# Gate and up products of a two-layer block as seven half-size products, with the weight sums on VectorE and Pool

### What does this kernel compute?

```python
def second_block(...):
    for l in range(DEPTH_2):        # 2 layers
        ...
        h = h + mix @ w_out[l]
        hn = rms_norm_2(h, ffn_norm[l])
        gu = hn @ w_gate_up[l]      # (512 x 1024) @ (1024 x 5632)
        h = h + (jax.nn.silu(gu[..., :D_FF]) * gu[..., D_FF:]) @ w_down[l]
    return rms_norm_2(h, final_norm)
```

### What was edited?

The 1024 x 256 weight piece of a block is taken as a 2x2 arrangement (two halves of K, gate and up), `h` as another (two halves of K, tokens 0 to 255 and 256 to 511), and the four quarter results come from seven half-size products p1 to p7 in place of eight (the Winograd form). Each product is 4 x 3 matmuls of 256 columns.

- Operands on the weight side: gate tile (p1, p2), three sums made in place over the raw tiles by VectorE (`sum_s3`, `sum_s2`, `sum_s4`), one by Pool (`sum_s1`, which waits for the previous block's last product p5); they are split like the tiles.
- Operands on the token side: sums of the normalized rows (`make_sums`), made once a layer on VectorE; 14 groups of 4 transposes in place of 8.
- Results: ScalarE keeps a copy of p1 (`keep`), VectorE joins the products to gate and up in four operations (`join`), ScalarE takes silu, and Pool multiplies (`gate_f`).
- `f` is stored raw, and its high and low parts are made over the space of the operands during and after the last block, so the down product takes its first half's tiles in the order `FIRST_DOWN`. The signs come out reversed, and `k.x` is updated by a subtraction.

```diff
-def ffn_tiles(w_out, w_gate_up, w_down):
-    halves = lambda w, order: [(w[2 * r * P:(2 * r + 2) * P, c * T:(c + 1) * T], T) for c in range(2) for r in order]
-    gates = [(w_gate_up[:, lo + m * P:lo + (m + 1) * P], P) for m in range(DFF // P) for lo in (0, DFF)]
-    return halves(w_out, MIX_ORDER) + gates + halves(w_down, range(DFF // P // 2))
+FIRST_DOWN = (4, 5, 6, 7, 2, 8, 9, 3, 0, 1, 10)
+F_ORDER = [2 * r + q for r in FIRST_DOWN for q in range(2)]
+def gate_tiles(w_gate_up):
+    return [w_gate_up[:, lo + m * P:lo + (m + 1) * P] for m in range(DFF // P) for lo in (0, DFF)]
+def ffn_tiles(w_out, first_gate, w_down):
+    halves = lambda w, c, order: [(w[2 * r * P:(2 * r + 2) * P, c * T:(c + 1) * T], T) for r in order]
+    out = [x for c in range(2) for x in halves(w_out, c, MIX_ORDER)]
+    return out + [(first_gate, P)] + halves(w_down, 0, FIRST_DOWN) + halves(w_down, 1, range(DFF // P // 2))
+class GateWeights:
+    RAW = 4
...
+        order = [("p1", 0), ("p2", 0), ("p7", 0), ("p6", 0), ("p3", 0), ("p4", 0), ("p1", 1), ("p5", 0)]
+        for u in range(1, units):
+            order += [(n, u + (n == "p1")) for n in ("p7", "p6", "p3", "p2", "p1", "p4", "p5") if u + (n == "p1") < units]
+        self.order, self.done = order, {x: i + 1 for i, x in enumerate(order)}
...
+    def load(self, sp, g):
+        u = g // 2
+        if g == 1:
+            sp.wait_ge(self.W.split_done, 7)
+        elif g == 2:
+            sp.wait_ge(self.W.split_done, 8)
+        elif g == 3:
+            sp.wait_ge(self.W.used, 8)
+        else:
+            sp.wait_ge((self.q1_split, self.q3_split)[g % 2], u - 1)
+        dst = self.raw[g % self.RAW][:].rearrange("p (k n) -> p k n", n=P)
+        sp.dma_start(dst, self.tiles[g].rearrange("(k p) n -> p k n", p=P)).then_inc(self.loaded[g % self.RAW], 16)
+    def sum_s3(self, v, u):
+        g, up = self.both_raw(u)
+        self.wait_loaded(v, 2 * u + 1)
+        if u == 0:
+            v.wait_ge(self.W.split_done, 9)
+        else:
+            v.wait_ge(self.g_split, u)
+        v.tensor_tensor(g[:, 0:T], g[:, 0:T], up[:, 0:T], ALU.add).then_inc(self.s3_ready, 1)
+    def sum_s1(self, p, u):
+        up = self.both_raw(u)[1]
+        p.wait_ge(self.s3_ready, u + 1)
+        p.tensor_tensor(up[:, 0:T], up[:, 0:T], up[:, T:], ALU.add).then_inc(self.s1_ready, 1)
+    def sum_s2(self, v, u):
+        g, up = self.both_raw(u)
+        if u > 0:
+            self.wait_used(v, "p6", u - 1)
+        v.drain()
+        v.tensor_tensor(self.s2_sum(u)[:], g[:, 0:T], up[:, T:], ALU.add).then_inc(self.s2_ready, 1)
+    def sum_s4(self, v, u):
+        g = self.both_raw(u)[0]
+        v.wait_ge(self.s2_ready, u + 1)
+        v.tensor_tensor(g[:, T:], g[:, T:], self.s2_sum(u)[:], ALU.add).then_inc(self.s4_ready, 1)
+    def g_hi(self, a, u):
+        self.wait_loaded(a, 2 * u)
+        if u == 1:
+            a.wait_ge(self.W.used, 8)
+        else:
+            self.wait_used(a, "p2", u - 2)
+        a.activation(self.g_slots[u % 2][0][:], self.both_raw(u)[0][:], ACT.Copy).then_inc(self.g_cast, 1)
+    def g_lo(self, v, u):
+        hi, lo = self.g_slots[u % 2]
+        v.wait_ge(self.g_cast, u)
+        v.tensor_tensor(lo[:], self.both_raw(u)[0][:], hi[:].bitcast(F32), ALU.subtract).then_inc(self.g_split, 1)
+    def q1_hi(self, a, u):
+        a.wait_ge(self.s4_ready, u + 1)
+        if u == 0:
+            a.wait_ge(self.W.used, 7)
+        else:
+            self.wait_used(a, "p3", u - 1)
+        a.activation(self.q1[0][:], self.both_raw(u)[0][:], ACT.Copy).then_inc(self.q1_cast, 1)
+    def q1_lo(self, v, u):
+        v.wait_ge(self.q1_cast, u + 1)
+        v.tensor_tensor(self.q1[1][:], self.both_raw(u)[0][:], self.q1[0][:].bitcast(F32), ALU.subtract).then_inc(self.q1_split, 1)
+    def q3_hi(self, a, u):
+        a.wait_ge(self.s1_ready, u + 1)
+        if u == 0:
+            a.wait_ge(self.W.used, 8)
+        else:
+            self.wait_used(a, "p5", u - 1)
+        a.activation(self.q3[0][:], self.both_raw(u)[1][:], ACT.Copy).then_inc(self.q3_cast, 1)
+    def q3_lo(self, v, u):
+        v.wait_ge(self.q3_cast, u + 1)
+        v.tensor_tensor(self.q3[1][:], self.both_raw(u)[1][:], self.q3[0][:].bitcast(F32), ALU.subtract).then_inc(self.q3_split, 1)
+    def s2_hi(self, a, u):
+        a.wait_ge(self.s2_ready, u + 1)
+        if u == 0:
+            a.wait_ge(self.W.used, 8)
+        a.activation(self.s2[0][:], self.s2_sum(u)[:], ACT.Copy).then_inc(self.s2_cast, 1)
+    def s2_lo(self, v, u):
+        v.wait_ge(self.s2_cast, u + 1)
+        v.wait_ge(self.s4_ready, u + 1)
+        v.tensor_tensor(self.s2[1][:], self.s2_sum(u)[:], self.s2[0][:].bitcast(F32), ALU.subtract).then_inc(self.s2_split, 1)
...
+        PLACE = {"p1": (0, 0), "p5": (0, 256), "p2": (1, 0), "p6": (1, 256), "p3": (2, 0), "p4": (2, 256), "p7": (3, 0)}
+        TURNED = ("p1", "p2", "p1", "p2", "p7", "p7", "p6", "p6", "p3", "p3", "p4", "p4", "p5", "p5")
+        def before_group(g):
+            if g < 4:
+                return xs[:, g // 2, (g % 2) * T:(g % 2 + 1) * T]
+            n, s = TURNED[g], g % 2
+            if n == "p3":
+                return xs[:, 2 + s, T:]
+            lo = {"p5": 0, "p7": T, "p6": 2 * T, "p4": 3 * T}[n]
+            return sums[s][:, lo:lo + T]
+        def make_sums(eng, s):
+            quarters, out = xs[:].rearrange("p t (b n) -> p (t b) n", n=T), sums[s]
+            taken = xs[:, 2 + s, 0:T].rearrange("p (a n) -> p a n", a=1).broadcast_to([P, 2, T])
+            eng.tensor_tensor(out[:, 0:2 * T].rearrange("p (a n) -> p a n", a=2), quarters[:, 2 * s:2 * s + 6:5, :], taken, ALU.subtract)
+            eng.drain()
+            eng.scalar_tensor_tensor(out[:, 2 * T:3 * T], out[:, 0:T], -1.0, xs[:, 2 + s, T:], ALU.mult, ALU.subtract)
+            eng.drain()
+            eng.scalar_tensor_tensor(out[:, 3 * T:], out[:, 2 * T:3 * T], -1.0, xs[:, s, T:], ALU.mult, ALU.subtract).then_inc(sums_ready[s], 1)
+        def wait_place(eng, i):
+            if i in (6, 7):
+                eng.wait_ge(G.q3_split, BLOCKS)
+            else:
+                G.wait_used(eng, ("p5", "p5", "p6", None, "p1", "p1", "p7", "p7", "p2", "p2", "p2")[i // 2], BLOCKS - 1)
+                if i >= 20:
+                    eng.wait_ge(joined, BLOCKS)
...
-                for m in range(BLOCKS):
-                    for j in range(2):
-                        n = GU + 2 * m + j
-                        W.wait(pe, n)
-                        if m >= 2:
-                            pe.wait_ge((sig_ready, f_ready)[j], m - 1)
-                        for q in range(KD):
-                            ins = mm3(pe, bk[4 + 2 * j + m % 2][:], W.tile(n, q), both(h, q), q == 0, q == KD - 1)
-                        ins.then_inc(W.used, 1)
-                for r in range(DR):
-                    pe.wait_ge(f_lo, 2 * r + 2)
-                    rows(DOWN + r, 0, r, DR - 1, fT, r)
-                pe.wait_ge(f_ready, BLOCKS)
+                        turn_middle(2 * t - 4)
+                        turn_middle(2 * t - 3)
+                def gate_product(n, u):
+                    bank, col = PLACE[n]
+                    out = bk[4 * (u % 2) + bank][:, col:col + 2 * P]
+                    G.wait_operand(pe, n, u)
+                    if n == "p5":
+                        pe.wait_ge(kept, u + 1)
+                    elif u >= 2:
+                        pe.wait_ge(joined, u - 1)
+                    hi, lo = G.operand(n, u)
+                    for q in range(4):
+                        at_q = slice(q * P, (q + 1) * P)
+                        ins = mm3(pe, out, (hi[:, at_q], lo[:, at_q]), both(hc[n], q), q == 0, q == 3)
+                    ins.then_inc(G.used, 1)
+                pe.wait_ge(x_added, 4)
+                for n, u in G.order:
+                    if u == 0 and n == "p7":
+                        for g in range(4, 8):
+                            turn_middle(g)
+                    elif u == 0 and n in ("p6", "p3", "p4"):
+                        for g in {"p6": (8, 9), "p3": (10, 11), "p4": (12, 13)}[n]:
+                            turn_middle(g)
+                    if (n, u) == ("p1", 1):
+                        pe.wait_ge(h_lo, 14)
+                    if u == 0:
+                        pe.wait_ge(h_lo, {"p1": 3, "p2": 4, "p7": 6, "p6": 8, "p3": 10, "p4": 12, "p5": 14}[n])
+                    gate_product(n, u)
+                    if (n, u) == ("p2", 0):
+                        pe.drain().then_inc(W.used, 1)
+                pe.wait_ge(joined, BLOCKS - 1)
+                for i, r in enumerate(FIRST_DOWN):
+                    pe.wait_ge(f_lo, 2 * i + 2)
+                    rows(DOWN + i, 0, i, DR - 1, fT, r)
+                pe.wait_ge(joined, BLOCKS)
...
+                def keep(u):
+                    G.wait_used(a, "p1", u)
+                    if u >= 2:
+                        a.wait_ge(joined, u - 1)
```

(158 more changed lines are left out.)

139 lines of the change are left out of this document (98 added, 41 removed).

### What does the profiler show before the change?

The page is one execution under the profiler, slowest core; times in us unless marked ns, Lnnn a source line. Parts: engine busy times, 40 slices in busy tenths (PEclk is TensorE's granted clock), DMA queues, the critical chain, the costliest instruction groups (busy, mean ns, idle before and its releaser), DMA issues. The chain is left out here.

```text
span 3437.1 us, 44411 instructions
## 1 busy us (share of the span) xinstructions
PE 3069.4 (89%) x17561; PEld 2178.1 (63%) x17561; DVE 1387.9 (40%) x2258; ACT 1115.5 (32%) x1938; POOL 250.7 (7%) x278
## 2 busy tenths in 40 slices
PE   7999999999698878887887698889999998889999
PEld 5777888878533333333333485868888775778887
DVE  6872566663430000000000467553332467553332
ACT  4672666762200000000000435432222336332222
POOL 0000332210000000000000000300000000300000
PEclk9999999999899999999999799999999998999999
DMA  5322222234699999999998520023333320023332
GB/s 135 89 76 80 74 68 68 74 91 136 251 379 429 429 429 429 430 429 429 429 429 357 157 74 13 6 93 98 96 95 104 94 57 1 20 92 96 98 98 92
DMA packets 361295, 612.37 MB, mean 178 GB/s; under 512 B 73952, under 2 KB 308224, under 8 KB 336384
## 3 DMA queue, kind: packets, MB, share of 16 engines
q1 hardware_dynamic: 351152, 598.72, 47.3%
q0 software_dynamic: 9216, 8.42, 0.7%
q10 hardware_dynamic: 720, 2.36, 0.2%
HBM read 605.23 MB, written 23.07 MB: 183 GB/s over the span
## 5 line engine op out<-in xcount | busy, mean ns | idle before, releaser
L268 ACT ACTIVATE f_hi<-f_raw 128x1024 fp32r<-128x1024 f32 x148 | 156.6, 1059 | 516.2 <-PE ff_bk L328 516.0
L1888 PE MATMUL ex_up<-ex_W,ex_XT 128*64 128x512 f32 x1024 | 249.9, 644 | 76.2 <-DMA ex_W<-in_w_expert_up_dram 76.2
L1888 PE MATMUL ex_gp<-ex_W,ex_XT 128*64 128x512 f32 x1024 | 241.3, 625 | 59.2 <-DMA ex_W<-in_w_expert_gate_dram 57.8
L326 PE MATMUL ff_bk<-h_b_hi,f_hi 128*128 128x512 f32 x704 | 276.1, 392 | 2.8 <-DVE h_b_lo L3860 2.8
L327 PE MATMUL ff_bk<-h_b_lo,f_hi 128*128 128x512 f32 x704 | 275.5, 391 | 0.0
L328 PE MATMUL ff_bk<-h_b_hi,f_lo 128*128 128x512 f32 x704 | 275.3, 391 | 0.0
L277 DVE TENSOR_TENSOR f_lo<-f_raw,f_hi 128x1024 fp32r<-128x1024 f32 x148 | 180.5, 1223 | 208.4 <-ACT f_hi L268 208.0
L1917 PE MATMUL ex_yp<-ex_W,ex_hT 128*64 128x512 f32 x1024 | 228.5, 598 | 34.3 <-DMA ex_W<-in_w_expert_down_dram 21.8
L1931 DVE TENSOR_TENSOR ex_hid<-ex_sg,ex_up 128x512 f32<-128x512 f32 x32 | 22.0, 688 | 580.7 <-PE ex_up L1888 580.7
L1888 PEld LDWEIGHTS ex_up<-ex_W,ex_XT 128*64 128x64 f32 x1024 | 89.6, 147 | 235.7 <-issue 235.7
L1888 PEld LDWEIGHTS ex_gp<-ex_W,ex_XT 128*64 128x64 f32 x1024 | 88.0, 144 | 211.3 <-issue 209.5
(11 more groups left out here) (612 smaller groups left out, 6305.8 us busy)
## 6 DMA issues: line engine op xcount, KB each, us to landing
ex_W<-in_w_expert_up_dram SPq DMA_DIRECT2D x64, 2048.0 KB, 37.6
ex_W<-in_w_expert_down_dram SPq DMA_DIRECT2D x64, 2048.0 KB, 38.4
ex_W<-in_w_expert_gate_dram SPq DMA_DIRECT2D x64, 2048.0 KB, 37.6
b_raw<-in_w_in_dram SPq DMA_DIRECT2D x88, 512.0 KB, 3.8
f_raw<-in_w_gate_up_dram SPq DMA_DIRECT2D x88, 512.0 KB, 3.7
f_raw<-in_w_down_dram SPq DMA_DIRECT2D x44, 512.0 KB, 3.5
m_raw<-in_w_in_dram SPq DMA_DIRECT2D x20, 512.0 KB, 4.1
m_early<-in_w_in_dram SPq DMA_DIRECT2D x20, 512.0 KB, 4.0
```

The lines of the kernel that those rows point to most:

```text
L268: a.activation(self.hi[n % self.SLOTS][:, to], self.raw[n % self.RAW][:, at], ACT.Copy).then_inc(self.cast, 1)
L326: pe.matmul(out, a[0], b[0], start=first, stop=False)
L1888: ins = pe.matmul(ps[part[e], :], XT[b][:, q, part[e]], row_view(slots[e], KD)[:, q, :], start=(q == 0), stop=(q == KD - 1))
```

### What were the times without the change?

| | before |
|---|---|
| median of 3 runs | 3445.44 us |
| the profiled execution's own time | 3438.87 us |
| its span | 3437.1 us |
| TensorE matmul (PE) busy | 3069.4 us, 89% |
| TensorE weight load (PEld) busy | 2178.1 us, 63% |
| VectorE (DVE) busy | 1387.9 us, 40% |
| ScalarE (ACT) busy | 1115.5 us, 32% |
| GpSimd (POOL) busy | 250.7 us, 7% |
| matmuls of the gate and up products | 3 lines x 704, mean 391 to 392 ns |

### What was expected?

TensorE, busy all 190 of 190 us, was taken as the bound. Cheaper blocks give 42 us, 33 remain with Pool slowing VectorE, less 4 at the edges: 29 us, so 3416 us, range 3397 to 3446.

### Did it help?

Run time went down by 1.1%.

| | before | after |
|---|---|---|
| median | 3444.74 us (4 runs, 3439.52 to 3446.58) | 3407.23 us (4 runs, 3400.27 to 3409.45) |
| ratio after / before | | 0.9892, 95% interval 0.9876 to 0.9908 |
| span of the profiled execution | 3437.1 us | 3405.6 us |
| TensorE matmuls, VectorE, Pool busy | 3069.4, 1387.9, 250.7 us | 3033.0, 1649.8, 366.2 us |

The kernel became 37.5 us faster. The line that answers the earlier trace rows is the windows view of the changed kernel: length, then busy (instructions) of PE, PEld, DVE, ACT, POOL, then granted clock, DMA share, GB/s. The first window lies in the second layer, the second in the first layer.

The account below looks back on a forecast made before the run.

Parts of the forecast that it names:

- TensorE sets the time in these blocks: Gate and up products of the second block's two layers: TensorE was busy all 190 of 190 us, VectorE 65.4.
- A 256-column matmul costs 0.1178 us, more than half of a 512-column one: Gate and up products: 84 such matmuls make a block 9.9 us, 0.96 less; 44 blocks give 42 us, not 60.
- VectorE's chain takes 9.5 us and leaves 0.4: Each block: splits, sums and join 8.9 us, 9.5 with an estimated 0.6 for drains and hand-overs; slack 0.4 us.
- Pool slows VectorE a little, 10.1 us instead of 9.9: Each block: if Pool beside VectorE slows it a little, the period is about 10.1 us; 33 of the 42 us remain.
- the rival that the prediction named: Blocks: Pool stretches VectorE's chain to 11.2 us, which sets the period; kernel takes 3464 us; chance of slower 0.15.
- The edges cost 2 us a layer: Before the products: 24 more transposes a layer and operand sums on VectorE, first two products earlier; about 2 us a layer lost.
- After the products little changes: After the products: the first four blocks of f that the down product takes are split during the last block.

### Why was the prediction right?

The main cause of the measured 37.5 us is the eighth of TensorE's columns that the change saves: with one product computed twice, so that a block streams as many columns as before, the kernel took 3461.99 us, 19.5 more than the kernel before. The saving is worth 57 us (19.5 + 37.5); everything else in the change costs about 20. The forecast was 3416 us (3397 to 3446), the measurement 3407.23. The main mechanism was right; that the number came so close is in part luck, as two terms were off by 21 and 12 us in opposite directions.

- **TensorE sets the time in these blocks.** Right, before and after: it was busy in every one of the 100 us looked at in both layers.
- **A 256-column matmul costs 0.1178 us, more than half of a 512-column one.** This was the term with the largest error. Its price was taken from another stage of this kernel, where such matmuls start 0.1178 us apart. A third stage in the same trace of before, the state-space branch, has both paces at a granted clock of 1.00: 16 rows of them at 0.113 to 0.114 us, 8 at 0.117 to 0.118. Here they start 0.1133 us apart, half of the 0.2267 of a 512-column one (the forecast had 0.2262, from a count over 190 us), and a block takes 9.52 us; only from the eighth block on did the first layer run at 0.1178, 9.89 us a block. Where the blocks' pace was forecast to bring 42 us, it brought 59.8 - 5.6 = 54.
- **VectorE's chain takes 9.5 us and leaves 0.4.** The sum of its operations (8.9) was right. The added 0.6 for drains and hand-overs came from no row, and no run shows it. Join to last split was 8.96 us: drains and hand-overs are paid back in part because one operation starts before the record of the one ahead has ended (1.14 us apart at 1.22 long). Without this the blocks could not have run at 9.52 us, as the slack of 0.36 us, from the end of the last split to the moment when TensorE needs it, shows. The forecast slack of 0.4 came out only because the chain and TensorE's block were both put too long by about the same. How little it is shows in the first layer: one stand of 0.43 us was enough to make TensorE late, and it went on at the slower pace; with one of VectorE's sums cut to 8 columns the stand stayed and the slower pace did not come. A drain put into TensorE's order did not call it up. But TensorE also came late in other blocks, by 3.5 us near the start of each layer, and kept the faster pace: the late split set the slower pace off in the first layer, and why there alone is open.
- **Pool slows VectorE a little, 10.1 us instead of 9.9.** Missed: beside the join, whose operations read PSUM, it slows nothing. But the rival that the prediction named is real. With Pool's sum let go as soon as its input was there, VectorE's sum and split took 1.82 and 2.31 us instead of 0.69 and 1.22, the chain 11.03 us, and the kernel 3459.66 us, slower than before the change; 3464 had been named for a chain of 11.2.
- **The edges cost 2 us a layer.** Too small, and no row stood behind it: they grew from 13.5 to 21.3 and 21.6 us, 7.9 a layer. In the first layer TensorE's waits account for 3.1 of the 7.7 us (7.1 to 10.2 us). The 24 more transposes are estimated at 2.6, from 12 in a row that took 1.53 us where the first 8 of them took 1.09: 0.11 each. TensorE's matmuls at a granted clock of 0.50 account for 1.6 (4.0 us over the full pace where it had been 2.4); the forecast had no such term. Behind the waits stands VectorE, busy 34.6 of 40.4 us there against 15.7 of 35.6. With the sums over the rows cut to 8 columns the stretches were 1.7 and 3.3 us shorter, 1.6 of the latter by the clock, and with Pool's sum for the second block moved off VectorE's split, 1.1 and 0.7.
- **After the products little changes.** Right: the first matmul of the down product starts 0.5 and 0.8 us after the last one of the blocks, against 0.2 before.

The two large errors nearly met: the pace brought 54 us for a forecast 33, the edges took 16 for a forecast 4, which is 38 against 29.

The Trainium skill, "TensorE: Matmul & The Clock Gate", section "Back-to-back issue gap", gives about 131 ns a matmul of 512 columns in a stream of weight loads and matmuls, and for an isolated matmul at the full clock a gap of N / 2.4 + 2.5 ns, which is 109 ns for 256 columns and 216 for 512. These kernels issue such a stream, and the traces have 226.7 ns for 512 columns and 113.3 (or 117.8) for 256. That does not bear out the 131; the 226.7 and 113.3 are 5 and 4% above the other formula, and the measurement decides. At the faster pace a product of half the width lost nothing to a fixed part here.

### What carries over to other kernels?

A product form with fewer multiplications pays on a kernel whose TensorE is never idle, if the sums that it asks of VectorE fit below the new, shorter period: add up VectorE's chain per block before writing it, and compare it with the new period and not with the old. Work given to Pool in order to relieve VectorE has to be placed in time as well, beside VectorE operations that read PSUM; the same two operations beside splits and sums from SBUF cost more than the whole gain. The price of a matmul of another width is better taken from several places in the trace, as it had two paces at one granted clock, in the trace of before too. Where a chain has slack of a few tenths of a microsecond, measure it to the moment when the waiting engine needs the result, and not to the chain's own next start.

### What did the runs show of the hardware that was not expected?

- 256-column matmuls of fp32r, each with a 128x128 weight load, have two steady paces at a granted clock of 1.00: 0.1133 us, half of the 512-column one, and 0.1178. In the changed kernel the slower began with a matmul that came 0.1 us late behind VectorE's split and stayed to the end of the layer, some 150 us. It did not follow a drain of TensorE with 0.5 us between two starts, nor a wait of 3.5 us; the kernel before shows both paces in its state-space branch.
- VectorE stood for 0.43 us between the same two operations of one join of the first layer in the traces of the changed kernel and of all six variants of it (at 2375 to 2391 us), never in the second layer. A drain stands there in the program; nothing in the profile ends the stand.
- VectorE with two inputs from SBUF and Pool at the same time do not share: the later one takes its own time and nearly all that is left of the other's (2.31 us for 1.22).
